# Pairs of ring slots handed out in turn, past the held ones, instead of by their last read

## The edit

The list is gone. Both engines now walk through the pairs in turn (slots 0, 2, 4, 0, ...) and step over pairs that are in `held`. A load of a `w_in` matrix holds its pair; a conditioning group doesn't. On SyncE's side the pair is dropped at the place in its program that answers to TensorE's last block of the matrix.

```diff
-    def two_slots(self, pairs):
-        self.pairs += 1
-        return 2 * pairs[self.pairs - 1]
+    def two_slots(self, hold=False):
+        s = self.pos % SLOTS
+        while s in self.held:
+            s = (s + 2) % SLOTS
+        self.pos = s + 2
+        if hold:
+            self.held.add(s)
+        return s
+
+    def drop(self, s):
+        self.held.discard(s)
...
-        def pairs_by_release():
...
-        PAIRS = pairs_by_release()
...
@@ SyncE @@
-            stream_two(w[:, 512:1024], ("v", 3))
+            held = stream_two(w[:, 512:1024], ("v", 3))
             ada_groups(1)
+            n.drop(held)
             ada_groups(1)
-            stream_units([unit(0), unit(1536)], [("hg", 1), ("hg", 3)])
+            held = stream_units([unit(0), unit(1536)], [("hg", 1), ("hg", 3)])
             ada_groups(1)
+            n.drop(held)
             ada_groups(1)
-            stream_units([unit(2048)], [("hg", 5)])
+            n.drop(stream_units([unit(2048)], [("hg", 5)]))
             ada_groups(1)
-            stream_two(w[:, 1024:1536], ("gate", 3))
+            held = stream_two(w[:, 1024:1536], ("gate", 3))
             ada_groups(1)
+            n.drop(held)
             ada_groups(1)
-            stream_units([unit(EH), unit(1536 + EH)], [("hg", 7), ("hg", 9)])
+            held = stream_units([unit(EH), unit(1536 + EH)], [("hg", 7), ("hg", 9)])
             ada_groups(4)
+            n.drop(held)
             ada_groups(2)
-            stream_units([unit(2048 + EH)], [("hg", 11)])
+            held = stream_units([unit(2048 + EH)], [("hg", 11)])
             ada_groups(1)
+            n.drop(held)
             ada_groups(5)
-            stream_two(w[:, 2560:3072], ("qk", 3))
+            held = stream_two(w[:, 2560:3072], ("qk", 3))
             ada_groups(3)
+            n.drop(held)
             ada_groups(1)
-            stream_two(w[:, 3072:3584], ("ml_v", 3))
+            held = stream_two(w[:, 3072:3584], ("ml_v", 3))
             ada_groups(3)
+            n.drop(held)
             ada_groups(2)
-            stream_two(w[:, 3584:4096], ("ml_gate", 3))
+            held = stream_two(w[:, 3584:4096], ("ml_gate", 3))
             ada_groups(1)
+            n.drop(held)
             ada_groups(2)
             ada_groups(sum(ADA_B))
...
@@ TensorE, for v; the others in the same way @@
-            s = n.two_slots(PAIRS)
+            s = n.two_slots(hold=True)
...
                 token_block(("v", t), s, t)
+                if t == 3:
+                    n.drop(s)
                 if t % 2 == 1:
                     conditioning()
```

More of the change, by code:

```diff
@@ L98, in __init__ @@
         self.pos = 0
-        self.pairs = 0
+        self.held = set()
     def slots(self, n):
@@ L388, in build @@
         S1_BLOCKS = len(RING_BLOCKS)
-        HG_UNITS = ("hg_a", "hg_a", "hg_b", "hg_c", "hg_c", "hg_d")
-        def weights_of(f):
-            return HG_UNITS[f[1] // 2] if f[0] == "hg" else f if f[0] == "ada" else f[0]
-        def pairs_by_release():
[L397 to L406, removed]
-        PAIRS = pairs_by_release()
         SPREAD_BANK = [{1: 2, 0: 4}, {1: 6, 0: 0}]
@@ L496, in ada_groups @@
                     ada_next[0] += 1
-                    s = n.two_slots(PAIRS)
+                    s = n.two_slots()
                     fill_two(s, I[name][j][:, col:col + GROUP])
@@ L1139, in _ @@
                 token_block(("v", t), s, t)
+                if t == 3:
+                    n.drop(s)
                 if t % 2 == 1:
                     conditioning()
-            s = n.two_slots(PAIRS)
+            s = n.two_slots(hold=True)
             for j in range(6):
                 if j == 4:
-                    s = n.two_slots(PAIRS)
+                    s = n.two_slots(hold=True)
                 unit_block(("hg", j), s + (j == 2 or j == 3), j % 2)
+                if j in (3, 5):
+                    n.drop(s)
                 if j % 2 == 1:
                     conditioning()
-            s = n.two_slots(PAIRS)
+            s = n.two_slots(hold=True)
             for t in range(4):
                 token_block(("gate", t), s, t)
+                if t == 3:
+                    n.drop(s)
                 if t % 2 == 1:
@@ L1172, in _ @@
                 if i in (0, 2):
-                    s_hg = n.two_slots(PAIRS)
+                    s_hg = n.two_slots(hold=True)
                 if i < 3:
@@ L1178, in _ @@
                 elif i == 4:
-                    s_qk = n.two_slots(PAIRS)
+                    s_qk = n.two_slots(hold=True)
                     chunk_block(("qk", 0), s_qk, 0)
@@ L1182, in _ @@
                     chunk_block(("qk", 3), s_qk, 3)
+                    n.drop(s_qk)
                 elif i == 6:
@@ L1200, in _ @@
                     unit_block(("hg", 7 + 2 * i), s_hg + i % 2, 1)
+                    if i > 0:
+                        n.drop(s_hg)
                 elif i == 3:
@@ L1205, in _ @@
                 elif i == 5:
-                    s_v = n.two_slots(PAIRS)
+                    s_v = n.two_slots(hold=True)
                     token_block(("ml_v", 0), s_v, 0)
@@ L1209, in _ @@
                     token_block(("ml_v", 3), s_v, 3)
+                    n.drop(s_v)
                 else:
@@ L1212, in _ @@
                     token_block(("ml_gate", 3), s_gate, 3)
+                    n.drop(s_gate)
                 for _ in range(2):
@@ L1233, in _ @@
                 elif i == 6:
-                    s_gate = n.two_slots(PAIRS)
+                    s_gate = n.two_slots(hold=True)
                     token_block(("ml_gate", 0), s_gate, 0)
```

2 lines of the change are left out of this document (1 added, 1 removed).

## What the kernel has to compute

```
mod = silu(c) @ ada_w[i] + ada_b[i]            # [1024] x [1024, 6144], four such layers
h = rmsnorm(x, g) * (1 + scale) + shift
aq, ai, ag, aff, afb, bqk, bv, bo, bg = split(h @ w_in)      # w_in: 1024 x 4112
...
o_a = hgrn2_chunk_scan(...)     # 4 heads x 2 directions, chunks of 32 tokens
o_b = mlstm_chunk_scan(...)     # 4 heads x 2 directions
y = (rmsnorm(concat(o_a, o_b), out_g) * gate) @ w_out
```

## The kernel as it stood

| | |
|---|---|
| median of 3 runs | 2978.73 us (2977.9 to 2980.01) |
| the profiled execution | 2978.73 us |
| its span | 2977.0 us |
| TensorE, busy | 2599.6 us (87%) |
| VectorE, busy | 848.3 us (28%) |
| read from HBM | 719.17 MB, 242 GB/s over the span |

### Profiler output for the unedited kernel

One profiled execution on the slowest core, in us unless ns is written; L12 is line 12 of the kernel. 1 busy time (PEld: TensorE's weight loads), 2 busy tenths in 40 slices (PEclk: granted clock), 3 DMA queues, 4 the chain that ended last, 5 costly groups with the idle time before them and its releaser, 6 DMA issues.

```text
span 2977.0 us, 34023 instructions
## 1 busy us (share of the span) xinstructions
PE 2599.6 (87%) x13714; PEld 1463.5 (49%) x13714; DVE 848.3 (28%) x1782; ACT 426.1 (14%) x794; POOL 203.2 (7%) x267
## 2 busy tenths in 40 slices
PE   5998986899999997999899888888789988888886
PEld 3454555444444444444486444444377944444443
DVE  3145638510020045300133211111167651111111
ACT  1032211110010013200101100000123411000001
POOL 3122111110010010000010000000000010000000
PEclk8999998899999999999999999999989999999998
DMA  6676578245453543244644599999943066999997
GB/s 243 213 238 245 201 259 286 92 164 168 136 191 132 169 145 99 101 147 159 236 155 146 225 415 420 419 418 420 367 133 99 6 219 243 413 418 420 419 421 303
DMA packets 264855, 721.87 MB, mean 242 GB/s; under 512 B 15248, under 2 KB 149040, under 8 KB 210864
## 3 DMA queue, kind: packets, MB, share of 16 engines
q1 hardware_dynamic: 251232, 690.00, 61.2%
q0 software_dynamic: 13520, 30.41, 3.1%
HBM read 719.17 MB, written 1.18 MB: 242 GB/s over the span
## 4 chain that ended last, share of the span: by engine, by line
PE 67%; DMA 19%; DVE 8%; SPq 2%; issue 2%; ACT 2%; POOL 0%; DVEq 0%; ACTq 0%; POOLq 0%
PE ps L891 23%; DMA ring<-in_moe_w_up 16%; PE ps L1504 9%; PE ps L998 7%; PE ps L916 5%; PE ps L1100 4%; PE ps L1082 2%; SPq L556 2%; DMA ring<-in_ada_w 2%; PE ps L1608 2%; PE ps L1054 2%; PE ps L1494 2%; PE ps L927 1%; PE ps L1444 1%; PE ps L1274 1%
## 5 line engine op out<-in xcount | busy, mean ns | idle before, releaser
L891 PE MATMUL ps<-ring,hT 128*128 128x512 f32 x1632 | 720.6, 596 | 16.6 <-ACT hT L1734 12.5
L891 PEld LDWEIGHTS ps<-ring,hT 128*128 128x128 f32 x1632 | 307.1, 191 | 382.5 <-issue 363.7
L1504 PE MATMUL ps<-arena 128*32 128x512 f32 x1536 | 271.3, 689 | 80.4 <-DMA ring<-in_moe_w_up 71.8
L1504 PE MATMUL ps<-ring,arena 128*32 128x512 f32 x512 | 270.6, 690 | 0.0
L1494 PEld LDWEIGHTS ps<-arena,h 128*128 128x128 f32 x1024 | 248.4, 334 | 17.6 <-issue 14.1
L1494 PE MATMUL ps<-arena,h 128*128 128x128 f32 x1024 | 245.2, 399 | 5.3 <-issue 5.3
L998 PE MATMUL ps<-ring,arena 128*128 128x512 f32 x528 | 232.2, 593 | 2.4 <-ACT arena L1800 2.4
L1504 PEld LDWEIGHTS ps<-arena 128*32 128x32 f32 x1536 | 69.7, 123 | 255.4 <-issue 198.8
L2274 DVE SCALAR_TENSOR_TENSOR arena<-ps,arena 128x256 f32<-128x256 f32 x66 | 28.0, 424 | 578.8 <-ACT arena L1796 578.6
L916 PE MATMUL ps<-hT,ring 128*128 128x256 f32 x768 | 172.3, 387 | 2.5 <-ACT hT L1734 1.5
L998 PEld LDWEIGHTS ps<-ring,arena 128*128 128x128 f32 x528 | 100.1, 190 | 127.7 <-issue 127.7
(11 more groups left out here) (530 smaller groups left out, 2437.8 us busy)
## 6 DMA issues: line engine op xcount, KB each, us to landing
ring<-in_moe_w_down SPq DMA_DIRECT2D x128, 1024.0 KB, 17.7
ring<-in_ada_w SPq DMA_DIRECT2D x48, 2048.0 KB, 12.2
arena<-in_moe_w_gate SPq DMA_DIRECT2D x96, 1024.0 KB, 11.7
arena<-in_moe_w_up SPq DMA_DIRECT2D x96, 1024.0 KB, 9.8
ring<-in_ffn_w_in SPq DMA_DIRECT2D x66, 1024.0 KB, 8.9
ring<-in_ffn_w_out SPq DMA_DIRECT2D x33, 1024.0 KB, 5.0
ring<-in_moe_w_gate SPq DMA_DIRECT2D x32, 1024.0 KB, 15.7
ring<-in_moe_w_up SPq DMA_DIRECT2D x32, 1024.0 KB, 17.8
```

Of the source, the lines that this page charges most:

```text
L891: m = pe.matmul(o3, lhsT_of(k), ring[:, a:a + 2, k * EH:(k + 1) * EH], start=start and k == 0, stop=stop and k == KC - 1)
L1504: m = pe.matmul(ps[a * CAP:(a + 1) * CAP, 6, :].rearrange("p (u c) -> p u c", u=2), x_slots[:, k, a * CAP:(a + 1) * CAP], slot_pair(gate_s ...
```

## Forecast, written ahead of the run

TensorE was taken to bound the kernel, so its stalls in the first stage are paid: seven delayed loads sum to 40.8 us, plus about 7 for the clock, 48 on 2978.7, giving 3026 us (range 3013 to 3036).

## On the chip

Slower: a run takes 1.8% more time than it did.

The changed kernel takes 3033.8 us (median of four runs, 3032.6 to 3040.0) against 2979.4 for the kernel before (four runs): a ratio of 1.018, with a 95% interval of 1.0165 to 1.0196. That is 54 us more, with 49 to 58 in the interval. The profiled execution took 3026.9 us, with a span of 3025.1, 48.1 more than before. The forecast was 3026 (3013 to 3036), slower.

What follows compares the result with a forecast made beforehand.

Steps and rivals of the forecast that it cites:

- step E: The ml_v load must wait for qk's block 3: delay 4.3 us, 4.4 with the clock.
- F: Group 31 must wait for ml_v's block 3; ml_gate's existing wait offsets part: delay 3.6 us, 4.8 with the clock.
- B: hg_c must wait for gate's block 3, and group 11's load queues behind it: together 4.1 us, 4.2 with the clock.
- The term for the clock: TensorE restarts at 1.2 GHz after most waits of 3 us and longer: about 7 us in all.
- G: Group 34 waits 8.2 us for ml_gate's block 3, partly covered by VectorE's out_g wait: delay 4.0, 6.0 with the clock.
- C: Group 15 must wait for hg block 9, group 16 queues behind it: together 12.9 us, 13.5 with the clock.
- D: Group 19 must wait for hg block 11: delay 7.7 us, 9.2 with the clock.
- Absorption: Rival: VectorE sets the scan's pace, so TensorE's stalls vanish in its waits; 3004 to 3018 us, chance 0.11.
- Quicker landing: Rival: loads into an empty queue land sooner, shortening 2 MB waits by some 2.5 us each; 3010 us, chance 0.03.
- A clock that doesn't fall: Rival: no slow restarts, 41 us longer, 3020 us; counted within the main case's chance of 0.76.
- Longer restarts: Rival: four waits slow what follows by 2 us more each, about 56 us; 3035 us, chance 0.05.
- Faster: Rival: loads TensorE waits on now, such as ml_gate, come sooner, giving back up to 12 us; 2967 us, chance 0.03.

Runs made afterwards that it cites:

- repeat: The changed kernel run once more, word for word, without any further change; timed ratio against the kernel before 1.0184 (1.0166 to 1.0202).
- group 34 alone: The kernel before with only group 34 moved to ml_gate's pair, last read by block 3; timed ratio against before 1.0031 (1.0020 to 1.0042).
- wide fill: The changed kernel with unread 512-column products in TensorE's waits for groups 15, 19, 31 and 34; timed ratio against before 1.0167 (1.0147 to 1.0187).
- group 15 alone: The kernel before with only group 15 moved to hg_c's pair, last read by block 9; timed ratio against before 1.0051 (1.0033 to 1.0068).

## Looking back

### Why the prediction was right, point by point

**The mechanism and the place.** All six long waits that the list of pairs gave are in the timeline where it put them: 4.29 (forecast 4.2), 2.76 (2.8), 10.02 (9.5), 7.91 (7.7), 7.68 (7.6) and 8.18 us (8.2). The seventh, ml_v, was forecast at 4.2 and is 2.59, because TensorE came to it 1.6 us late itself, at the lower clock (3.11 for group 26); the delay of step E is 4.5 all the same, as the landing sets it. ml_gate's wait is gone, as F had it. The second wait of B, group 11's, is none, because the block ahead of it ran slowly (8.83) and ended after the landing; the step is 3.9 for the 4.2 forecast.

**What was mis-sized.** The term for the clock was too small. Up to the end of the first scan the forecast had 51.5 us: 45.0 of waits (A to F, and G's 8.2 before its cover) and 6.5 for the clock. The changed kernel's stretch is 55.2 longer, its repeat's 58.9. Of these, slow products are 14.6 and 15.3, and idle time 40.6 and 43.6. The idle time is no measure of the 45.0, since a slow piece ahead of a load uses up part of the wait for it, as at group 11 and `ml_v`, and the forecast's 6.5 is only what no wait swallows. But 3.7 and 7.4 us are over.

C was 13.5 and measured 15.4, 14.6 and, alone, 13.5. Of the 1.9 too little, 0.9 is group 16's load, which ends its wait 15.9 us behind block 9 for the 15.0 of the forecast (15.3 in the repeat); the rest is what follows at the lower clock, the outputs above all. Nothing had been set for the variation of pieces behind waits that were there before; it shows as 1.0 to 3.0 us in column D (the gate rows behind their unchanged 9.7 us wait: 9.52 for 8.52). The landings were those of the rows, 9.3 to 9.8 us for a load that is first in the queue, and 9.2 to 10.3 in the repeat. The Trainium skill ("DMA: Bandwidth & Descriptors", Anatomy of one DMA) fits 2.0 us and the bytes over 436 GB/s to transfers issued by way of GpSimd; for 2 MB that would be some 6.8 us by estimate, and the four long waits would then have been 5 to 7 us. The runs don't bear that out for one load of 2 MB from SyncE, and even two halves take 8.0.

**G.** The reading of the chain was right: the out_g wait no longer binds, and 3.5 us of 10.0 are covered with group 34 alone. Its size varies more than forecast, 5.0 to 8.9 without a fill. The forecast cover of 4.2 is there in the first profile of the changed kernel, whose second scan is 4.6 us shorter than before, and hardly in the repeat, where it is 1.2 shorter (116.7 us for 118.0). What sets it was not found.

**The clock.** The rule "slow behind most waits of 3 us and longer" was right for most of these rows and too sharp: a group behind a 2.3 us wait was slow in the changed kernel (3.11) and not before, and group 31 behind a remaining 2.67 was not. That the clock and not the load is the cause is shown by the wide fill: the same load, landing within 0.4 us of the same moment behind block 9, and group 15 takes 1.93 us at a granted clock of 1.00 in place of 3.60 at 0.50. The Trainium skill ("TensorE: Matmul & The Clock Gate", Part 1) has the two levels that the windows show as 0.50 and 1.00, and the fall by idling.

**The gap between the profile and the time.** The profiled difference of 48.1 us matches the forecast of 48 better than it should: it holds 2.5 us of luck at the start and the lowest G of all. The timed difference, 54 us, is the better measure, and the forecast is short of it by 6; C, D and G, which came out larger in the one profile or the other, are where that lies.

**The rivals.** Absorption: ruled out by group 15 alone (13.5 us of 13.5). Quicker landing: ruled out by the landings. A clock that doesn't fall: ruled out by the 0.50 behind the 10.0 us wait. Longer restarts: in part, as the 3.7 and 7.4 us above are that rival's kind, and its 3035 lies nearer to the timed 3033.8 than 3026 does; but they were not 2 us more at each long wait, group 15, 19, 31 and 34 taking 1.3 to 1.7 us more than at full rate. Faster, through ml_gate's earlier load: the load did land before it was wanted, and gave back the 2.8 us that it could, inside F. That D comes through in full was seen only in the changed kernel, not alone.

### What to carry to other kernels

When buffers are handed out in turn, write down for each load the last read that it must wait for and the first read that wants it, and count the work that lies between: if that is less than the landing time (here some 9.5 us for 2 MB, 8.0 to 8.5 as two halves), the engine waits for the difference, at every such place. In this kernel, taking the buffer whose last read is earliest left no such wait above 2.8 us in the first scan; stepping over held buffers and landing on one just dropped made seven, up to 10.0. Count the load behind it in the queue as well (3 of C's 15 us), and the slow restart of TensorE (some 1.5 us a time). A few wide products in the wait took that away here and many small ones didn't; what is saved is lost again where the next piece waits for a load or for VectorE.

### What the runs showed of the hardware that was not expected

- Two loads of 1 MB, issued 0.4 to 0.5 us apart, land 8.0 to 8.2 us after the first issue, one of 2 MB after 9.6 to 10.0, in the same places of the same kernel (groups 15, 19 and 34). SyncE takes 0.4 to 0.5 us to issue a half, so 0.9 for both, and 0.5 to 0.6 for a whole one.
- With 1088 extra small matmuls in four waits, TensorE stood idle for 1.6 to 3.6 us inside a fill or a group, for no semaphore, while loads of the ring were under way. Whether it lacked instructions, and whether the loads slow their fetching, wasn't tried apart.
- A wait that was there before can cost more in a changed kernel. The gate rows behind an unchanged 9.7 us wait took 8.4 and 8.5 us in the two profiles of the kernel before, and 8.4 to 10.1 in the ten others that kept the wait. Why is open.
- Stages that are the same in two kernels differ between executions: by up to 3.7 us in a step of the first stage (G, in two profiles of the changed kernel), by up to 10 behind it. Of a change worth 5 us, only steps read from rows could tell.
